# Expert loops written out, weight signals split, and the final scale moved to VectorE in a mixture-of-experts block

## The diff under test

1. VectorE applies rstd and g_final to all four tiles in one pass each; before, ScalarE and GpSimd did so for tiles 0 and 1.
2. The read-back of y_rows has one semaphore for each half tile instead of one for each tile.
3. Each ring slot has a semaphore for gate/up and another for down; gate_up waits for the first, down for the second.
4. The expert loops of SyncE, GpSimd, ScalarE, VectorE and TensorE are written out: no Fori over experts, and constants for registers.

```diff
-        expert_in = [sem(f"expert_in{r}") for r in range(RING)]
+        gate_up_in = [sem(f"gate_up_in{r}") for r in range(RING)]
+        down_in = [sem(f"down_in{r}") for r in range(RING)]
...
-        y_in = [sem(f"y_in{t}") for t in range(T)]
+        y_in = [[sem(f"y_in{t}_{k}") for k in range(2)] for t in range(T)]
...
-            with sp.Fori(0, (NE - RING) // RING) as i:
-                for r in range(RING):
-                    reload(RING + RING * i + r, r, RING * i + r)
-            for e in range(NE - NE % RING, NE):
+            for e in range(RING, NE):
                 reload(e, e % RING, e - RING)
...
             for t in range(T):
-                if t < 2:
-                    sp.wait_ge(out_ready, t + 1)
-                else:
-                    sp.wait_ge(last_out_ready, t - 1)
+                sp.wait_ge(out_ready, t + 1)
                 sp.dma_start(out_rows[t], acc[:, t, :]).then_inc(out_stored, 16)
...
-            pool.wait_ge(gfin_in, 16)
-            for t in range(2):
-                pool.wait_ge(x3_normed, t + 1)
-                pool.tensor_tensor(acc[:, t, :], acc[:, t, :], gfin, ALU.mult).then_inc(out_ready, 1)
...
-            expert_step(0, 0, True, False)
-            with act.Fori(0, 5) as i:
-                for r in range(RING):
-                    expert_step(1 + RING * i + r, (1 + r) % 2, False, False)
-            expert_step(NE - 1, (NE - 1) % 2, False, True)
+            for e in range(NE):
+                expert_step(e, e % 2, e == 0, e == NE - 1)
...
-                if t < 2:
-                    act.wait_ge(x3_rstd, t + 1)
-                    act.activation(acc[:, t, :], x_sb[:, t, :], ACT.Copy, scale=stat[:, 6, t:t + 1]
-                                   ).then_inc(x3_normed, 1)
...
-            with dve.Fori(0, 2) as i:
-                for r in range(ROWS):
-                    step(YB + 1 + ROWS * i + r, (YB + 1 + r) % 2, (YB + 1 + r + AHEAD) % ROWS, r % YB, 0, True, True,
-                         (scattered[r % YB], 16 * (ROWS // YB * i + r // YB + 1)))
...
+            for e in range(NE):
+                step(e, e % 2, (e + AHEAD) % ROWS, (e - 1) % YB, max(3 - e, 0), e + AHEAD + 1 < NE, e + AHEAD < NE,
+                     (scattered[(e - 1) % YB], 16 * ((e - 1) // YB)) if e > YB else None)
...
-                    dve.wait_ge(y_in[t], 32)
+                    dve.wait_ge(y_in[t][k], 16)
...
             gated(0)
+            dve.wait_ge(gfin_in, 16)
             for t in range(T):
                 if t + 1 < T:
                     gated(t + 1)
                 rstd3(t)
-                if t >= 2:
-                    dve.wait_ge(x3_rstd, t + 1)
-                    dve.wait_ge(gfin_in, 16)
-                    dve.scalar_tensor_tensor(acc[:, t, :], x_sb[:, t, :], stat[:, 6, t:t + 1], gfin,
-                                             ALU.mult, ALU.mult).then_inc(last_out_ready, 1)
+                dve.wait_ge(x3_rstd, t + 1)
+                dve.scalar_tensor_tensor(acc[:, t, :], x_sb[:, t, :], stat[:, 6, t:t + 1], gfin,
+                                         ALU.mult, ALU.mult).then_inc(out_ready, 1)
...
-                pe.wait_ge(expert_in[slot], weights)
+                pe.wait_ge(gate_up_in[slot], 32 * (e // RING + 1))
                 gate_up(xt[:, b2], 2 + b2, slot, gate_up_done)
                 if not first:
                     if y_free:
                         pe.wait_ge(y_ready, e - 2)
                     pe.wait_ge(hid_t_ready, e)
+                    pe.wait_ge(down_in[(e - 1) % RING], 16 * ((e - 1) // RING + 1))
                     down(hid_t[:, 1 - b2], 6 - b2, (slot - 1) % RING, down_done)
...
-            for e in range(3):
-                step(e, e % 2, e, (e + 1) % XG, 16 * ((e + 1) // XG + 1), 48, e == 0, False, True, True)
-            with pe.Fori(0, 2) as i:
-                for r in range(2 * RING):
-                    step(3 + 2 * RING * i + r, (1 + r) % 2, (3 + r) % RING, (4 + r) % XG,
-                         16 * (2 * RING // XG * i + (4 + r) // XG + 1), 48 * (2 * i + (3 + r) // RING + 1),
-                         False, True, True, True)
-            for e in range(3 + 4 * RING, NE):
-                step(e, e % 2, e % RING, (e + 1) % XG, 16 * ((e + 1) // XG + 1), 48 * (e // RING + 1),
-                     False, True, e + AHEAD < NE, e + 1 < NE)
+            for e in range(NE):
+                step(e, e % 2, e % RING, (e + 1) % XG, 16 * ((e + 1) // XG + 1),
+                     e == 0, e >= 3, e + AHEAD < NE, e + 1 < NE)
```

More of the change, by code:

```diff
@@ L328, in build_block @@
         x3_rstd = sem("x3_rstd")
-        x3_normed = sem("x3_normed")
         out_ready = sem("out_ready")
-        last_out_ready = sem("last_out_ready")
         out_stored = sem("out_stored")
@@ L355, in load_down, with load_expert @@
                           down_dram[e]).then_inc(done, 16)
-        def load_expert(eng, e, slot, done):
-            load_gate_up(eng, e, slot, done)
-            load_down(eng, e, slot, done)
+        def load_expert(eng, e):
+            load_gate_up(eng, e, e % RING, gate_up_in[e % RING])
+            load_down(eng, e, e % RING, down_in[e % RING])
         block = ctx.enter_context(nc.Block())
@@ L406, in _ @@
             sp.wait_ge(mod_rows_ready, ROUNDS)
-            load_expert(sp, 0, 0, expert_in[0])
-            load_expert(sp, 1, 1, expert_in[1])
+            load_expert(sp, 0)
+            load_expert(sp, 1)
             sp.wait_ge(z_done, 2 * CT + CT + T)
-            load_expert(sp, 2, 2, expert_in[2])
-            load_expert(sp, 3, 3, expert_in[3])
+            load_expert(sp, 2)
+            load_expert(sp, 3)
             sp.wait_ge(conv_out, CT)
             sp.wait_ge(sgu_out, CT)
-            load_expert(sp, 4, 4, expert_in[4])
+            load_expert(sp, 4)
             sp.wait_ge(xn2_turned, T)
@@ L418, in _ @@
             sp.wait_ge(x2_ready, 2 * T)
-            load_expert(sp, 5, 5, expert_in[5])
+            load_expert(sp, 5)
             def reload(e, slot, old):
@@ L424, in reload @@
                 sp.wait_ge(step_passed, old + 1)
-                load_gate_up(sp, e, slot, expert_in[slot])
+                load_gate_up(sp, e, slot, gate_up_in[slot])
                 sp.wait_ge(down_done, old + 1)
-                load_down(sp, e, slot, expert_in[slot])
-            with sp.Fori(0, (NE - RING) // RING) as i:
-                for r in range(RING):
-                    reload(RING + RING * i + r, r, RING * i + r)
-            for e in range(NE - NE % RING, NE):
+                load_down(sp, e, slot, down_in[slot])
+            for e in range(RING, NE):
                 reload(e, e % RING, e - RING)
@@ L442, in _ @@
                 for k in range(2):
-                    sp.dma_start(y_back[:, t, k], back[t, k]).then_inc(y_in[t], 16)
+                    sp.dma_start(y_back[:, t, k], back[t, k]).then_inc(y_in[t][k], 16)
             for t in range(T):
-                if t < 2:
-                    sp.wait_ge(out_ready, t + 1)
-                else:
-                    sp.wait_ge(last_out_ready, t - 1)
+                sp.wait_ge(out_ready, t + 1)
                 sp.dma_start(out_rows[t], acc[:, t, :]).then_inc(out_stored, 16)
@@ L547, in extra @@
                     pool.sem_inc(ov_free, 1)
-            for e in range(3):
+            for e in range(NE):
                 if e:
-                    gather(e + AHEAD, (e + AHEAD) % XG, (e + AHEAD) % ROWS, True)
+                    if e + AHEAD < NE:
+                        gather(e + AHEAD, (e + AHEAD) % XG, (e + AHEAD) % ROWS, True)
                     scatter(e - 1, (e - 1) % YB, (e - 1) % ROWS)
-                extra(e)
-            with pool.Fori(0, 2) as i:
-                for r in range(ROWS):
[L557 to L564, removed]
                 extra(e)
@@ L1077, in _ @@
             dve.wait_ge(gt2_ready, 1)
-            for e in range(YB + 1):
-                step(e, e % 2, (e + AHEAD) % ROWS, (e - 1) % YB, max(3 - e, 0), True, True, None)
-            with dve.Fori(0, 2) as i:
-                for r in range(ROWS):
-                    step(YB + 1 + ROWS * i + r, (YB + 1 + r) % 2, (YB + 1 + r + AHEAD) % ROWS, r % YB, 0, True, True,
-                         (scattered[r % YB], 16 * (ROWS // YB * i + r // YB + 1)))
-            for e in range(YB + 1 + 2 * ROWS, NE):
-                step(e, e % 2, (e + AHEAD) % ROWS, (e - 1) % YB, 0, False, False,
-                     (scattered[(e - 1) % YB], 16 * ((e - 1) // YB)))
+            for e in range(NE):
+                step(e, e % 2, (e + AHEAD) % ROWS, (e - 1) % YB, max(3 - e, 0), e + AHEAD + 1 < NE, e + AHEAD < NE,
+                     (scattered[(e - 1) % YB], 16 * ((e - 1) // YB)) if e > YB else None)
             dve.wait_ge(scattered[(NE - 1) % YB], 16 * ((NE - 1) // YB))
@@ L1363, in down, with step @@
                 last.then_inc(got, 1)
-            def step(e, b2, slot, bg, tokens, weights, first, y_free, find, nxt):
```

(16 more changed lines are left out.)

## The program it belongs to

```python
def hier_moe(h, ...):                      # 512 tokens of 1024, 32 experts, 2 chosen for each token
    ...
    y = jnp.zeros_like(t)
    for e in range(N_EXPERTS):
        hid = jax.nn.silu(t @ w_gate[e]) * (t @ w_up[e])      # 1024 -> 256
        y = y + gates[:, e:e + 1] * (hid @ w_down[e])         # 256 -> 1024
    return y.reshape(B, S, D)

def reference(x, c, ...):
    ...                                    # convolution and gated-MLP mixing, then:
    x = x + gt2[:, None, :] * hier_moe(h, ...)
    return rms_norm(x, g_final)            # x * rsqrt(mean(x*x) + EPS) * g_final
```

## The kernel as it stood

| what | us |
|---|---|
| median of 3 runs (599.59 to 602.51) | 599.74 |
| the profiled execution's own time | 599.07 |
| its span, first to last instruction | 597.4 |
| TensorE busy (matmuls) | 475.6 |
| VectorE / ScalarE / GpSimd busy | 253.2 / 175.3 / 89.2 |
| TensorE's last 8 matmuls (down of step 31), start and duration | 564.30, 1.94 |
| first half tile read back is issued | 570.30 |
| last VectorE pass (final scale of tile 3), start and duration | 592.74, 1.28 |
| GpSimd's multiply by g_final, two of them, each | 2.35 |

### Its profile

The page is one execution under the profiler, slowest core; times in us unless marked ns, Lnnn a source line. Parts: engine busy times, 40 slices in busy tenths (PEclk is TensorE's granted clock), DMA queues, the critical chain, the costliest instruction groups (busy, mean ns, idle before and its releaser), DMA issues. The chain is left out here.

```text
span 597.4 us, 7995 instructions
## 1 busy us (share of the span) xinstructions
PE 475.6 (80%) x2597; PEld 242.1 (41%) x2598; DVE 253.2 (42%) x466; ACT 175.3 (29%) x433; POOL 89.2 (15%) x104
## 2 busy tenths in 40 slices
PE   0869999999996899964699995579468999999800
PEld 0324434434443344643455552235234555555400
DVE  2123985978899715246222222022101222222247
ACT  5120000125544312222543331123113333333123
POOL 5001000000000000021232222013202222221103
PEclk9979999999999899985799999589867999999955
DMA  8999656034504993005299999949959899999173
GB/s 340 415 377 391 268 199 242 1 133 150 228 0 164 418 419 126 35 35 212 66 363 379 369 408 379 404 165 374 378 177 394 315 376 393 375 382 378 37 283 146
DMA packets 39392, 159.77 MB, mean 267 GB/s; under 512 B 7390, under 2 KB 8926, under 8 KB 28062
## 3 DMA queue, kind: packets, MB, share of 16 engines
q1 hardware_dynamic: 30688, 147.60, 64.3%
q0 software_dynamic: 5408, 8.43, 4.4%
q10 hardware_dynamic: 3230, 2.88, 1.4%
HBM read 154.94 MB, written 12.85 MB: 281 GB/s over the span
## 5 line engine op out<-in xcount | busy, mean ns | idle before, releaser
L1348 PE MATMUL ps<-ring,work 128*64 128x256 f32 x1056 | 131.1, 404 | 3.7 <-ACT work L738 3.7
L738 ACT ACTIVATE work<-ps,mod_col,a_col 128x64 f32<-128x64 f32 x264 | 81.7, 417 | 137.8 <-PE ps L1340 137.8
L1173 PE MATMUL ps<-ring 128*128 128x512 f32 x256 | 115.2, 606 | 2.7 <-DMA ring<-in_w_in 2.7
L1348 PEld LDWEIGHTS ps<-ring,work 128*64 128x64 f32 x1056 | 77.7, 146 | 44.8 <-issue 8.6
L844 DVE SCALAR_TENSOR_TENSOR work<-ring,conv_c,work 128x512 f32<-128x512 f32 x120 | 83.3, 746 | 1.2
L1173 PEld LDWEIGHTS ps<-ring 128*128 128x128 f32 x256 | 49.2, 194 | 66.4 <-issue 62.1
L1014 DVE TENSOR_TENSOR work<-work,ps 128x128 f32<-128x128 f32 x33 | 9.5, 289 | 152.7 <-ACT work L744 152.7
L1360 PE MATMUL ps<-ring,work 128*64 128x512 f32 x264 | 62.4, 593 | 1.3 <-DVE work L1018 1.3
L1252 PE MATMUL ps<-work 128*128 128x512 f32 x128 | 57.5, 607 | 2.0 <-DVE work L896 2.0
L522 POOL DMA_INDIRECT y_rows<-work x32 | 36.4, 1136 | 150.5 <-DVE work L1023 136.5
L1124 PE MATMUL ps<-ring 128*32 128x512 f32 x192 | 25.1, 627 | 17.6 <-DMA ring<-in_w_ada 17.6
(11 more groups left out here) (172 smaller groups left out, 318.7 us busy)
## 6 DMA issues: line engine op xcount, KB each, us to landing
ring<-in_w_gate SPq DMA_DIRECT2D x32, 1024.0 KB, 13.9
ring<-in_w_up SPq DMA_DIRECT2D x32, 1024.0 KB, 16.6
ring<-in_w_down SPq DMA_DIRECT2D x32, 1024.0 KB, 14.9
ring<-in_w_ada SPq DMA_DIRECT2D x24, 1024.0 KB, 9.8
ring<-in_w_in SPq DMA_DIRECT2D x4, 2048.0 KB, 22.0
work<-in_w_out SPq DMA_DIRECT2D x1, 4096.0 KB, 14.2
ring<-y_rows SPq DMA_DIRECT2D x8, 512.0 KB, 7.4
x_sb<-in_x SPq DMA_DIRECT2D x4, 512.0 KB, 6.7
```

The lines of the kernel that those rows point to most:

```text
L738: last = act.activation(dst[:, k, :], ps[:, bank, k * SLOTS:(k + 1) * SLOTS], ACT.Identity, bias=mod_col[:, 0, k:k + 1], scale=a2_col[:, k ...
L1173: last = pe.matmul(ps[:, bank, :], w[:, k, cols * P:(cols + 1) * P], h_t[:, k, :], start=(k == 0), stop=(k == KC - 1))
L1348: last = pe.matmul(ps[SLOTS * j:SLOTS * (j + 1), bank, 0:2 * P].rearrange("p (g f) -> p g f", g=2), src[:, k, :], w[:, :, k, j * P:(j + 1) ...
```

## On the chip

Run time went down by 3.6%.

| | us | ratio to before, 95% interval |
|---|---|---|
| before, median of 4 runs | 599.66 (599.47 to 602.51) | |
| after, median of 4 runs | 580.16 (574.93 to 584.41) | 0.9639 [0.9564, 0.9713] |
| profiled execution after: its time, its span | 574.93, 573.2 | |

The change gained 19.5 us in the medians. The execution that was profiled is the fastest of its four, so the traces show 24.2 us (597.4 to 573.2) where the medians show 19.5. The ratio leaves out a run over 1.5% above the fastest of its kernel, here that of 584.41, though its mean clock of 0.912 is near the 0.914 to 0.92 of the other three, and in the last experiment, a repeat of the changed kernel, those of 587.37 and 588.29.

What follows compares the result with a forecast made beforehand. TensorE's expert steps and the weight transfers were taken to bound the kernel almost equally; 599.7 less 28 there and 2.5 in the tail gave 569, stated as 572 us for colliding transfers, range 562 to 587.

Steps and rivals of the forecast that it cites:

- the sum behind it: Whole kernel: 599.7 less 28 for the expert steps and 2.5 for the end gives 569 us; 572 was stated.
- the tail: Last 27 us, y_rows read back and normalised: VectorE passes without GpSimd beside them and an earlier first half tile, 2.5 us gained.
- The jump back: TensorE's one backward jump, ahead of step 15: idle times of 8.91 and 4.91 us should go, 13.8 us.
- Registers: TensorE's 24 looped expert steps: register operands and waits seem to cost about 0.66 us a step, 16 us.
- the two limits meet: Expert steps: TensorE's end near 537 us and the weights' limit near 538 nearly coincide, so 28 us gained.
- TensorE's own limit: Expert steps: without loop costs TensorE's end comes forward by 30 us, to about 537 us.
- that of the transfers: Expert steps: 89.7 MB of DMA at 385 GB/s end near 532 us, the last step near 538.
- The split of the signals: Expert steps: gate/up starts one 1 MB load earlier, which matters only if TensorE waits for weights; 0 to 2 us.
- The way to a slower end: Expert steps: longer straight code fetched late, TensorE stands still three times for 13.8 us, ending at 609 us; chance of slower 0.04.

## Afterwards

### Why the prediction was right, and where its sum was off

The forecast was 572 us, 562 to 587, faster; measured were 580.16. The direction and the mechanisms held; the stated time was 8 us too good, the sum behind it (569) 11 us.

**The main cause.** TensorE's loop over the expert steps is gone. Writing out that one loop and nothing else took the kernel from 601.26 to 587.15 us, 14.1 us less, where the whole change brought 19.5. The rest is the tail (3.4 us alone) and perhaps the split signals. The loops of the other four engines bring nothing that shows: all loops written out, with the tail but without the split, took 584.88 us, and TensorE's loop alone less the tail's 3.4 would be 583.7. A difference of one or two us would not show here.

**The jump back.** The prediction counted 13.8 us for TensorE's idle time ahead of step 15, in which it waited for nothing that the profile shows. Right as to what goes: with the loop's steps laid out straight, but every register kept, that idle time vanished. Not all of it reached the end: the kernel took 591.43 us against 600.19, 8.8 us less, and TensorE now waited 4.9 us for weights. The Trainium skill, "Runtime: NRT & Kernel Launch", section "Instruction fetch mechanics", says that a taken branch to code outside the two pages at hand must first fetch its target by DMA. The trace agrees in place and in order of time: the idle times stand at the jump, packets of 16,384 bytes of instructions land at 430.75 and 436.73 us, between weights at 359 and 408 GB/s, and TensorE goes on at 432.67 and 438.14. It is not proof that each of the two idle times was one fetch: the profile doesn't say whose packets they are. A hint that should have loaded the code early shortened them only from 13.8 to 11.7 us and made the kernel 10.3 us slower, with a new stall of 6.56 us behind the loop. What shows for fetching is the order of time in all of these: with the hint, too, such a packet landed 1.5 to 1.9 us before TensorE went on, at the jump and behind the loop.

**Registers.** The prediction counted 0.66 us a step, as the price of register operands and waits inside the loop, 16 us in all. Right as a duration: steps went from 7.22 to 6.50 us. But of that little reached the end: with the jump gone, taking the registers away too was worth 4 to 5 us (ratios of 0.9807 and 0.9783 in two measurements against 0.9868), as TensorE only came earlier to weights that had not landed.

**The step that missed** is "the two limits meet, so I count 28 us", TensorE's own limit near 537 us and that of the transfers near 538. The weights were to be there near 532 us, at 385 GB/s, and TensorE was to end 6 us behind them, near 538. Both terms were too small. In the trace of the changed kernel the slices from 301 to 530 us carry 380 GB/s in the mean (the sum of 16 slices of 14.33 us is 87.2 MB), and another 2.1 MB follow in the next slice, at a falling rate. The last gate/up waits for its weights until 536.88 us, almost 5 us later than 532. From there to the end of TensorE's last matmul, at 545.31, it is 8.4 us and not 6. The trace of the kernel before had this length to be read, from the start of its last gate/up to 566.24, 8.5 us:

```profile
557.77 3.67 PE L1348 MATMUL ps<-ring,work 128*64 128x256 f32 x32
```

So TensorE ended 20.9 us ahead of before, not 28. And that was the fastest execution; in one of 580.33 us the last gate/up started at 540.23, took 5.36 us in place of 3.67, and TensorE ended at 550.35. TensorE's own limit was sized well, and if anything too high: 537 us was forecast. With most columns of the down weights not loaded from expert 6 on, so that weights never ran short, it ended at 532.0 and the kernel took 561.8 us.

**The clock, which the sum left out.** In the last eight steps of the changed kernel TensorE waited 10.1 us for weights, before each gate/up block. Behind waits of 2.30, 2.17 and 1.39 us the block took 6.42, about 5.4 and 5.36 us in place of 3.67, about 6 us more; behind five others, of 0.17 to 1.43 us, it took 3.67. The granted clock was 0.91 of full speed in that stretch, a mean between its two levels of 1.2 and 2.4 GHz, against 1.00 when the weights were cut down. So a short wait can cost more than its length, but not each one does. Some of this hides behind the next load, since the transfers don't wait for TensorE as long as a slot is free; how much of it reaches the end wasn't measured by itself.

**The split of the signals** was given 0 to 2 us. It stays within what can't be settled here: without it the kernel took 584.88 us (582.53 to 587.29), with it 580.16 and 583.85 in two other sets, and the intervals overlap.

**The tail** was given 2.5 us; it brought 3.4 alone (597.85 against 601.26). Two of VectorE's passes, each beside a GpSimd multiply, had taken 3.40 us; without it they take 1.28. The Trainium skill, "SBUF — State Buffer", section "Terms", says that VectorE and GpSimd share a pair of ports which one holds for a whole instruction while the other stands still. The trace agrees: the 2.1 us that the pass was longer are near the 2.35 us of the multiply. The two passes gave back 4.2 us and the two added ones cost 2.6. The first pass started 3.38 us behind the first read-back's issue in place of 4.79, another 1.4 us. The prediction named both parts, 1.7 and 1.3 us, and then counted 2.5 of the 3.0.

**The way to a slower end**, code fetched late again and again in the longer program, did not come. Single short idle times for nothing do stand in the straight code: 0.7 us in step 7 of the changed kernel (1.2 in its second trace), and 3.13 us in step 5 with TensorE's loop alone written out. In all, TensorE's idle time for nothing in the expert steps of the changed kernel is 5.2 us in 15 pieces, none over 1.2.

### What to carry to other kernels

An engine that stands still with nothing to wait for, once, at the point where its loop jumps back, is a loop that costs; lay out the loop of that one engine and look again, as the other engines' loops may cost nothing. Before counting such a gain, find what comes next: here the weights needed nearly the same time, so 30 us of TensorE's time turned into 16 to 21. Sum the bytes still to come at the mean rate that a full stretch of this very trace holds, add the last step at its whole length as the trace has it, and leave room for the clock that short waits can take.

### What the runs showed of the hardware that was not expected

- A jump back in a TensorE loop of 12 steps cost 8.91 and then 4.91 us of standing still under a full DMA (359 and 408 GB/s in those stretches), with a gate/up block of 5.24 us behind it.
- In the ten traces TensorE stood idle for nothing for over 1.5 us nine times after step 0: at the jump in the three kernels that have it, and once each in step 28 with the hint (6.56 us) and in the straight code of two kernels (3.13 and 1.57 us). Each time a packet of 16,384 bytes of instructions landed within the idle time, 1.4 to 1.9 us before TensorE went on. The shorter ones, up to 1.4 us and most of them ahead of find_rows, have no packet landing in them.
- One branch prefetch hint made the same kernel slower, 610.5 us against 600.19: the stall at the jump stayed at 7.00 and 4.69 us, and one of 6.56 us came up behind the loop.
- The kernel that the transfers bound spreads more from run to run: its eight runs took 574.93 to 588.29 us, the kernel before 596.84 to 602.23 in 13 runs of one set and 598.7 to 602.0 in seven of another; with most of the down loads cut away the spread was 560.85 to 563.0.
